# Two 64-token chunks of a recurrent tile kept side by side instead of in masked 128x128 blocks

### What is the reference?

```python
def wkv_scan(S0, r, w, k, v, kk, a):
    def step(S, inp):
        r_t, w_t, k_t, v_t, kk_t, a_t = inp
        sa = jnp.einsum('bhvk,bhk->bhv', S, -kk_t)
        S = (S * w_t[:, :, None, :] + sa[..., None] * (kk_t * a_t)[:, :, None, :]
             + v_t[..., None] * k_t[:, :, None, :])
        return S, jnp.einsum('bhvk,bhk->bhv', S, r_t)
```

### What was edited?

The two chunks' blocks now lie side by side: on partitions 0 to 63 the first chunk, on 64 to 127 the second, each with 64 columns per head, where the 128x128 blocks had 128. Each product of such a block becomes two products of 64x64 corners, one per chunk, and the masks and VectorE and GpSimd operations on the blocks of the inversion get 64 columns per head (256 for four heads instead of 512). The eight masking operations at the start of a tile become four that take two heads each. WT, the block that the chain reads, is produced in two banks and copied in two operations. In `outputs` the gate's products move ahead of the token-by-token products.

```diff
-    strict_up = same & (t < s)
-    incl_up = same & (t <= s)
+    row, col = t % CH, np.arange(CH)[None, :]
+    strict_up, incl_up = row < col, row <= col
...
+        chunks = lambda ti: [slice(ch * CH, ch * CH + min(tiles[ti][1], CH)) for ch in range(2 if ti else 1)]
+        wide = lambda ti: min(tiles[ti][1], CH)
...
                         for i in range(HP):
-                            mm = pe.matmul(ps[0:n, 2 + q, i * n:(i + 1) * n], msk[0:n, 4 * q + i, 0, 0:n], X[0:n, q, i, 0:n],
-                                           start=True, stop=True)
+                            for r in chunks(ti):
+                                mm = pe.matmul(ps[r, 2 + q, i * nw:(i + 1) * nw], msk[r, 4 * q + i, 0, 0:nw], X[r, q, i, 0:nw],
+                                               start=True, stop=True)
                         mm.then_inc(s_T, 1)
...
                         for i in range(HP):
                             if l < len(levels) - 1:
-                                pe.matmul(ps[0:n, 4 + q, i * n:(i + 1) * n], XT[0:n, q, i, 0:n], T1[0:n, q, i, 0:n],
-                                          start=True, stop=True)
-                            mm = pe.matmul(ps[0:n, 6 + q, i * n:(i + 1) * n], T1[0:n, q, i, 0:n], XT[0:n, q, i, 0:n],
-                                           start=True, stop=True)
+                                for r in chunks(ti):
+                                    pe.matmul(ps[r, 4 + q, i * nw:(i + 1) * nw], XT[r, q, i, 0:nw], T1[r, q, i, 0:nw],
+                                              start=True, stop=True)
+                            for r in chunks(ti):
+                                mm = pe.matmul(ps[r, 6 + q, i * nw:(i + 1) * nw], T1[r, q, i, 0:nw], XT[r, q, i, 0:nw],
+                                               start=True, stop=True)
                         mm.then_inc(s_XX, 1)
...
+                mm.then_inc(s_from_state, 1)
+                gate(slice(p0, p0 + P), P, 2, 0)
+                pe.wait_ge(s_from_state, ti)
                 for i in range(HP):
                     for q in range(2):
                         h = 2 * i + q
                         hs = slice(h * DH, (h + 1) * DH)
-                        pe.matmul(ps[:, 6 + q, i * DH:(i + 1) * DH], msk[:, 4 * q + i, 3, :], tok[:, ti % 2, 3, hs],
-                                  start=False, stop=False, skip_group_check=True)
-                        pe.matmul(ps[:, 6 + q, i * DH:(i + 1) * DH], msk[:, 4 * q + i, 1, :], U[:, hs],
-                                  start=False, stop=(i == HP - 1), skip_group_check=True)
-                gate(slice(p0, p0 + P), P, 2, 0)
+                        for r in chunks(ti):
+                            pe.matmul(ps[r, 6 + q, i * DH:(i + 1) * DH], msk[r, 4 * q + i, 3, 0:CH], tok[r, ti % 2, 3, hs],
+                                      start=False, stop=False, skip_group_check=True)
+                        for r in chunks(ti):
+                            mm = pe.matmul(ps[r, 6 + q, i * DH:(i + 1) * DH], msk[r, 4 * q + i, 1, 0:CH], U[r, hs],
+                                           start=False, stop=(i == HP - 1), skip_group_check=True)
+                mm.then_inc(s_Y, 1)
...
-                    act.activation(WT[:, :, :], ps[:, 2, :].rearrange("p (i t) -> p i t", i=HP), ACT.Copy).then_inc(s_UWc, 1)
+                    for ch in range(2):
+                        ins = act.activation(WT[:, :, ch * CH:(ch + 1) * CH], ps[:, WBANK[ch], 0:HP * CH].rearrange("p (i t) -> p i t", i=HP),
+                                             ACT.Copy)
+                    ins.then_inc(s_UWc, 1)
...
-                for at in range(8):
-                    i, q = at // 2, at % 2
-                    dve.wait_ge(s_A, 8 * ti + at + 1)
-                    dve.tensor_tensor(msk[0:n, 4 * q + i, :, 0:n], ps[0:n, 4 + i % 2 * 2 + q, 0:4 * n].rearrange("s (x t) -> s x t", x=4),
-                                      c("mask4")[0:n].rearrange("s (x t) -> s x t", x=4)[:, :, 0:n], ALU.mult).then_inc(s_Am, 1)
+                nw = wide(ti)
+                for at in range(4):
+                    j, q = at // 2, at % 2
+                    dve.wait_ge(s_A, 4 * ti + at + 1)
+                    dve.tensor_tensor(msk[0:n, 4 * q + j:4 * q + j + 3:2, :, 0:nw],
+                                      ps[0:n, 4 + 2 * j + q, :].rearrange("s (i c) -> s i c", i=2)[:, :, 0:4 * nw].rearrange("s i (x t) -> s i x t", x=4),
+                                      c("mask4")[0:n].rearrange("s (x t) -> s x t", x=4)[:, :, 0:nw].unsqueeze(1).broadcast_to([n, 2, 4, nw]),
+                                      ALU.mult).then_inc(s_Am, 1)
```

More of the change, by code:

```diff
@@ L56, in constant_table, with level @@
     t, s = np.arange(P)[:, None], np.arange(P)[None, :]
-    same = (t // CH) == (s // CH)
     parts = {}
     parts["ident"] = (t == s)
-    strict_up = same & (t < s)
-    incl_up = same & (t <= s)
+    row, col = t % CH, np.arange(CH)[None, :]
+    strict_up, incl_up = row < col, row <= col
     parts["mask4"] = np.concatenate([strict_up, incl_up, strict_up, incl_up], 1)
-    def level(l):
-        return (t // (2 * l) == s // (2 * l)) & ((t // l) % 2 == 1) & ((s // l) % 2 == 0)
+    def level(l, i=row, j=col):
+        return (i // (2 * l) == j // (2 * l)) & ((i // l) % 2 == 1) & ((j // l) % 2 == 0)
     parts["first"] = level(1)
-    parts["firstT"] = level(1).T
+    parts["firstT"] = level(1, col, row)
     for l in (2, 4, 8, 16, 32):
@@ L593, in phase_rwkv @@
         lnw, lnb = unused[:, 0:RWW], unused[:, RWW:2 * RWW]
+        WBANK = (2, 5)
         VR = 4
@@ L640, in phase_rwkv @@
         s_A0, s_X = sem("A0"), sem("X")
+        s_from_state = sem("from_state")
         s_XT0 = sem("XT0")
@@ L719, in prepare @@
                     pe.wait_ge(s_S, 2 * ti - 1)
-                for i in range(HP):
-                    if i == 1 and ti:
+                nw = wide(ti)
+                for j in range(2):
+                    if j and ti:
                         pe.wait_ge(s_yc, ti)
[L724 to L733, removed]
+                    for i in (j, j + 2):
+                        for w, src in enumerate((m.bt, m.kt)):
+                            for q in range(2):
+                                rows = slice(q * DH, (q + 1) * DH)
+                                at = 256 * (i // 2) + w * 2 * nw
+                                for r in chunks(ti):
+                                    t = slice(p0 + r.start, p0 + r.stop)
+                                    mm = pe.matmul(ps[r, 4 + 2 * j + q, at:at + 2 * nw].rearrange("s (x t) -> s x t", x=2),
+                                                   src[rows, i, t], m.ar[rows, i, :, t], start=True, stop=True)
+                                if w and i >= 2:
+                                    mm.then_inc(s_A, 1)
+                pe.wait_ge(s_Am, 4 * ti + 1)
                 if ti >= 2:
@@ L738, in prepare @@
                         rows = slice(q * DH, (q + 1) * DH)
-                        mm = pe.matmul(ps[0:n, 4 * q, i * n:(i + 1) * n], m.ar[rows, i, 0, span], m.bt[rows, i, span],
-                                       start=True, stop=True)
+                        for r in chunks(ti):
+                            t = slice(p0 + r.start, p0 + r.stop)
+                            mm = pe.matmul(ps[r, 4 * q, i * nw:(i + 1) * nw], m.ar[rows, i, 0, t], m.bt[rows, i, t],
+                                           start=True, stop=True)
                         if i == HP - 1:
@@ L756, in prepare @@
                             pe.wait_ge(s_XT0, 2 * ti + q + 1)
-                            pe.wait_ge(s_Am, 8 * ti + 8)
+                            pe.wait_ge(s_Am, 4 * ti + 4)
                             if ti >= 2:
@@ L774, in prepare @@
                             h = 2 * (hd % 4) + hd // 4
-                            mm = pe.matmul(ps[0:n, 0, h * DH:(h + 1) * DH], msk[0:n, hd, 2, 0:n],
-                                           tok[0:n, ti % 2, 3, h * DH:(h + 1) * DH], start=True, stop=True)
+                            for r in chunks(ti):
+                                mm = pe.matmul(ps[r, 0, h * DH:(h + 1) * DH], msk[r, hd, 2, 0:nw],
+                                               tok[r, ti % 2, 3, h * DH:(h + 1) * DH], start=True, stop=True)
                         mm.then_inc(s_AV, 1)
@@ L792, in prepare @@
                     h = 2 * i + q
-                    mm = pe.matmul(ps[0:n, 3, h * DH:(h + 1) * DH], XT[0:n, q, i, 0:n], AV[0:n, h * DH:(h + 1) * DH],
-                                   start=True, stop=True)
+                    for r in chunks(ti):
+                        mm = pe.matmul(ps[r, 3, h * DH:(h + 1) * DH], XT[r, q, i, 0:nw], AV[r, h * DH:(h + 1) * DH],
+                                       start=True, stop=True)
                 if ti > 0:
@@ L798, in prepare @@
                             h = 2 * i + q
-                            mm = pe.matmul(ps[q * DH:(q + 1) * DH, 2, i * P:(i + 1) * P], tok[0:n, ti % 2, 0, h * DH:(h + 1) * DH],
```

(50 more changed lines are left out.)

### What does the profiler show before the change?

One profiled execution on the slowest core, in us unless ns is written; L12 is line 12 of the kernel. 1 busy time (PEld: TensorE's weight loads), 2 busy tenths in 40 slices (PEclk: granted clock), 3 DMA queues, 4 the chain that ended last, 5 costly groups with the idle time before them and its releaser, 6 DMA issues.

```text
span 2042.0 us, 21391 instructions
## 1 busy us (share of the span) xinstructions
PE 1734.7 (85%) x6682; PEld 930.8 (46%) x6682; DVE 1449.5 (71%) x3139; ACT 815.5 (40%) x2300; POOL 942.3 (46%) x825
## 2 busy tenths in 40 slices
PE   7996867887787788999788899889899978899786
PEld 5862336667663433446333344434444633336231
DVE  2778635566557688785888778687878688786765
ACT  0121223242322345544454555444554544444442
POOL 3887624555630344444444443344444444444452
PEclk9998967899997899999998999999999999999999
DMA  7453221111215699999999999999999999999996
GB/s 259 159 186 123 63 83 47 53 59 56 63 32 209 281 394 418 414 417 408 400 409 413 396 411 418 404 411 410 405 384 419 404 421 407 421 409 390 422 407 279
DMA packets 103327, 620.95 MB, mean 304 GB/s; under 512 B 12100, under 2 KB 15556, under 8 KB 36272
## 3 DMA queue, kind: packets, MB, share of 16 engines
q0 software_dynamic: 85792, 580.97, 71.1%
q1 hardware_dynamic: 17424, 38.63, 5.2%
HBM read 613.89 MB, written 5.59 MB: 303 GB/s over the span
## 4 chain that ended last, share of the span: by engine, by line
PE 29%; DMA 18%; DVE 14%; ACT 3%; issue 2%; POOL 0%; POOLq 0%; ACTq 0%; DVEq 0%
PE ps L1718 21%; DMA p_ring<-in_peer_uv_dram,p_idx 18%; DVE p_ring L1955 5%; PE ps L1665 4%; PE ps L1641 2%; ACT L1828 1%; ACT p_dg L1834 1%; PE ps L1611 1%; DVE p_work L1929 1%; DVE p_ia L1930 1%; DVE share L1874 1%; DVE p_work L1927 1%; ACT p_wgt L1830 1%; DMA p_ring<-in_peer_uv_dram,p_idr 1%; DVE share L1878 1%
## 5 line engine op out<-in xcount | busy, mean ns | idle before, releaser
L1718 PE MATMUL ps<-p_ring,p_dg 128*128 128x512 f32 x2048 | 971.2, 628 | 155.5 <-ACT p_dg L1834 148.3
L1551 POOL DMA_INDIRECT p_ring<-in_peer_uv_dram,p_idx x512 | 585.1, 1143 | 808.7 <-PE ps L1718 699.9
L1955 DVE CUSTOM_DVE_ANT_0 p_ring<-p_ring,share 128x1024 f32<-128x1024 f32 x512 | 616.5, 1225 | 273.7 <-DMA p_ring<-in_peer_uv_dram,p_idx 269.6
L1718 PEld LDWEIGHTS ps<-p_ring,p_dg 128*128 128x128 f32 x2048 | 397.0, 200 | 692.5 <-issue 433.3
L1828 ACT ACTIVATE p_gel<-p_dot 128x1 f32<-128x1 f32 x512 | 103.2, 202 | 583.5 <-DVE p_dot L1955 582.4
L1834 ACT ACTIVATE p_dg<-table_long,p_wgt 128x128 f32<-128x128 f32 x512 | 205.7, 402 | 16.7
L1830 ACT ACTIVATE p_wgt<-p_gel,p_gate 128x1 f32<-128x1 f32 x512 | 150.8, 295 | 16.6
L275 PE MATMUL ps<-xT,w_ring 128*128 128x268 f32 x448 | 105.7, 400 | 10.5 <-DMA xT<-in_xT_dram 6.4
L1120 POOL TENSOR_TENSOR w_out<-w_out,share 128x512 f32<-128x512 f32 x56 | 71.7, 1280 | 92.4 <-ACT share L1020 91.3
L300 PE MATMUL ps<-w_ring,xT 128*128 128x512 f32 (+1 forms) x224 | 104.9, 624 | 3.8 <-ACT kv L402 3.8
L275 PEld LDWEIGHTS ps<-xT,w_ring 128*128 128x128 f32 x448 | 87.7, 196 | 28.5 <-issue 6.4
(11 more groups left out here) (401 smaller groups left out, 2048.7 us busy)
## 6 DMA issues: line engine op xcount, KB each, us to landing
w_ring<-in_w_in_dram SPq DMA_DIRECT2D x5, 2048.0 KB, 9.0
p_ring<-in_peer_uv_dram,p_idx POOLq DMA_INDIRECT x512, 10.2
w_out<-in_w_out_dram SPq DMA_DIRECT2D x2, 2048.0 KB, 10.9
wq<-in_pk_wq_dram SPq DMA_DIRECT2D x1, 4096.0 KB, 13.6
xT<-in_xT_dram SPq DMA_DIRECT2D x4, 536.0 KB, 6.4
kv<-in_w_in_dram SPq DMA_DIRECT2D x1, 2048.0 KB, 12.5
w_out<-q_rows POOLq DMA_DIRECT2D x8, 256.0 KB, 3.7
share<-in_x_tok_dram SPq DMA_DIRECT2D x4, 512.0 KB
```

The source lines that it names most:

```text
L1551: pool.indirect_dma_start(out=dst, out_offset=None, in_=io[table], in_offset=bass.IndirectOffsetOnAxis(ap=at, axis=0)).then_inc(s_to, 16)
L1718: mm = pe.matmul(acc[:, a, :], dg[:, j % DG, :], Vr[:, j % R, a * 512:(a + 1) * 512], start=(at == 0), stop=(at == SLOTS - 1), skip_group_ ...
L1955: dve.tensor_tensor_reduce(Ur[:, r, :], Ur[:, r, :], x, 1.0, 0.0, ALU.mult, ALU.add, dot[:, j % RC:j % RC + 1]).then_inc(s_dot, 1)
```

### How long did it take before?

| | before |
|---|---|
| median of 3 runs | 2043.5 us (2042.43 to 2051.9) |
| span of the profiled execution | 2042.0 us |
| TensorE busy (PE), 6682 instructions | 1734.7 us, 85% |
| weight loads (PEld), 6682 instructions | 930.8 us, 46% |
| VectorE busy (DVE), 3139 instructions | 1449.5 us, 71% |
| ScalarE busy (ACT) | 815.5 us, 40% |
| GpSimd busy (POOL) | 942.3 us, 46% |
| mean granted TensorE clock | 0.931 of full speed |

### What did the forecast say?

VectorE was taken to become the limit of the inversion levels, at 4.7 us each. Savings of 19 us a tile, 76 us in four, less 6 us for waits, gave 1973 us, 8 times in 10 between 1956 and 1996.

### Faster or slower?

The kernel now needs 2.8% less time.

| | before | after |
|---|---|---|
| median | 2044.7 us (4 runs, 2042.4 to 2051.9) | 1986.5 us (4 runs, 1982.6 to 1989.5) |
| ratio | | 0.9716, 95% interval 0.9687 to 0.9744 |
| span of the profiled execution | 2042.0 us | 1987.4 us |
| recurrence, first to last mark (below) | 302.9 us | 239.5 us |
| PEER, first to last expert row's dot product of the main groups | 1317.9 us | 1330.2 us |

What follows compares the result with a forecast made beforehand.

Steps and rivals of the forecast that it cites:

- the recurrence's gain moves the end: Recurrence: what is saved in its four full tiles should move the kernel's end, because PEER begins only after it.
- two corner products cost half of a block: Inversion levels, TensorE: at 26 ns per 64x64 instruction each pair costs half a block; about 2.7 us per level leave TensorE.
- The feared outcome: Narrow products get no cheaper; 288 more instructions add some 30 us per tile, about 2140 us in all; slower: 0.03.
- VectorE then becomes the limit: Inversion levels: six VectorE operations save 1.6 us, normalisation pieces (about 1.6 us) stay, so VectorE sets 4.7 us per level.
- Two microseconds saved in each of four levels: Inversion levels: 6.65 us falls to 4.7 us, 8 us saved in four levels, and 3 us in the fifth.
- The other terms: Elsewhere per tile: masks 2.5 us, GpSimd's XT operations 3 us, `outputs` and AV products 2.5 us saved; second WT copy costs 0.2.
- 6 for waits: Whole recurrence: 6 us taken off the saving for waits on ScalarE and GpSimd, which still serve sixteen cache pages per tile.

### Why was the prediction right, and where its terms were off?

The prediction was 1973 us, between 1956 and 1996, and the kernel took 1986.5 us, 58 us less than before; a repeat took 1980.25 us against 2050.4 us. The main cause is in the five levels in which each tile's triangular matrices are inverted: each 128x128 product became two 64x64 corner products that together take about half as long (34 ns an instruction and twice as many, against 121 ns), and the VectorE operations between them became half as wide (0.42 us against 0.69 us). Issuing each corner product of the levels twice gave back 28.9 of the 63.4 us by which the recurrence became shorter (302.9 to 239.5 us); widening the VectorE operations to 512 columns gave back 21.8 us; both together gave back 39.3 us. The other 24 us lie in the steps around the levels, which no run separated one from another.

**That the recurrence's gain moves the end: right.** It ended 67.9 us earlier and PEER, the last phase, began 66.8 us earlier (686.8 to 620.0 us).

**That two corner products cost half of a block: right.** The rate was taken from 64x64 products elsewhere in the kernel, 26 ns an instruction; in the levels sixteen took 0.54 us, 34 ns each, against 121 ns for a full one. The Trainium skill bears on this in "TensorEngine Tiling (Array Packing)", Key Properties: different tiles of the array load weights and multiply in parallel. By that rule the two chunks' corners, which lie in different rows and columns of the array, should overlap. The 34 ns are in keeping with it, but no run here issues successive products on one and the same corner, so the overlap is not told apart from the lower cost of a smaller block. The feared outcome, products that get no cheaper when narrower, did not come: the earlier products with 64 moved columns, at 0.12 us, had still used 128 rows and 128 columns of weights. The kernel before also had products with 64 columns of weights and 128 moved columns, those for WT, and sixteen of their instructions took 0.85 us, 53 ns each:

```profile
519.06 0.85 PEld L799 LDWEIGHTS ps<-XT,tok 128*64 128x64 f32 x16
```

So what got cheaper here is the block of weights. The price of the feared outcome was also counted on 288 more instructions a tile; the profile after has 352 (1408 in four tiles).

**That VectorE then becomes the limit: near the truth in three tiles, not in the first.** The step was that the pieces of an earlier tile's normalisation between VectorE's operations stay, so that VectorE sets the level at 4.7 us. In the level of the third tile for which it was worked out, VectorE is busy 5.26 of 5.86 us, and in the level ahead of it 4.37 of 5.09 us: nearly always, if not alone. From the end of one tile's inversion to the end of the next, the three tiles with normalisation took 16.3 us longer in sum with the VectorE operations widened and 19.4 us longer with the products doubled; the second figure is large in either case, because doubled products are long enough to set the pace again. In the first full tile, where nothing stands between the levels, the step failed: a level fell from 6.62 to 4.21 us, more than the 2 us forecast, and VectorE is busy only 2.36 us of it. There the limit is a loop through both engines: the second head group's products, its additions, the next level's first product on it. The corners alone are worth 1.49 us of that level (6.62 us before, 5.13 us with corners and wide VectorE operations), and the narrow VectorE operations another 0.92 us (5.13 to 4.21); while the products were issued twice, narrow operations were worth 0.54 us (7.08 to 6.54).

**Two microseconds saved in each of four levels: too much where the normalisation stands.** Predicted were 4.7 us a level. In the third tile, from first product to first product, 9.55, 6.71, 6.65 and 10.69 us became 6.25, 5.09, 5.86 and 9.64 us: 6.8 us saved instead of 8, and that includes part of what the shorter GpSimd operations ahead of the levels brought. One cause is in the line of the normalisation's bonus term, which reads two tiles of the on-chip memory. The view of that line before, after, and with the products issued twice (min/median/max in ns):

```profile
L1255 DVE TENSOR_TENSOR ysq<-tok,rks x3: 691/692/694, 421.2 to 570.9; 128x512 f32<-128x512 f32 x3
```

```profile
L1281 DVE TENSOR_TENSOR ysq<-tok,rks x3: 1998/2002/2003, 390.6 to 507.4; 128x512 f32<-128x512 f32 x3
```

```profile
L1281 DVE TENSOR_TENSOR ysq<-tok,rks x3: 691/691/692, 406.2 to 537.9; 128x512 f32<-128x512 f32 x3
```

The instruction is unchanged and took 1.3 us longer in each of three tiles. In the timeline after, it lies over an addition of GpSimd, which now meets it, and the level's additions wait behind it:

```profile
449.86 2.00 DVE L1281 TENSOR_TENSOR ysq<-tok,rks 128x512 f32<-128x512 f32 x1
450.03 1.28 POOL L1142 TENSOR_TENSOR w_out<-w_out,share 128x512 f32<-128x512 f32 x1
...
451.90 0.42 DVE L1207 TENSOR_TENSOR X<-ps,X 128x256 f32<-128x256 f32 x1
```

The Trainium skill, "SBUF — State Buffer", section SBUF: two separate sides, has a rule for this: a VectorE operation with two inputs in SBUF, the on-chip memory, and a GpSimd operation that reads SBUF exclude each other for a whole instruction. The traces agree. In both traces of the changed kernel the operation took 1.99 to 2.00 us all six times and ended 0.55 to 0.57 us after the GpSimd addition; in the three traces of the kernel before, and with the products doubled, the VectorE operations widened or both, no GpSimd addition lies over it and it took 0.69 us all eighteen times. Another VectorE operation with two such inputs (`share<-share,eend`, at each tile's start) does the same: in 22 of its 32 instances in the eight traces a GpSimd addition lies over it, and it ended 0.55 to 0.57 us after that addition each time; in the other ten it took 0.69 us. No run moved the addition alone, but the wait is hard to read otherwise. Less the 1.3 us, the level of 5.86 us would be some 4.55 us, near the 4.7 us forecast. In the runs with doubled products or wide operations this loss was absent, so what they gave back is understated by up to 3.9 us. The passage from the fourth to the fifth level fell by 1.05 us in that tile: it runs through the rest of the normalisation, a ScalarE copy and a transposition, which the change does not shorten.

**The other terms: about right.** In the third tile the stretch ahead of the first level fell from 10.11 to 7.43 us, the stretch behind the fifth level's first product from 11.25 to 6.57 us, and from there to the tile's results from 20.14 to 17.32 us; with the levels that is 16.9 us, where 19 us a tile were forecast. The whole recurrence gave 63.4 us (62.1 us in a repeat) where 70 us were predicted, 76 less 6 for waits; the 6 us were not measured by themselves.

**What was not foreseen.** Ahead of the recurrence 3 us were gained: its first mark, the end of the first inversion, stands at 304.1 to 305.8 us in five traces of the changed layout and at 307.3 to 308.8 us in three of the kernel before. The table of masks that is loaded at the start is smaller (1415.5 to 1063.5 KB), which may be the reason; it was not isolated. And in the profiled execution PEER took 12.3 us longer with the same instructions (1330.2 against 1317.9 us). The change is not needed for that: the changed kernel took 1316.6 us there in a repeat, and the kernel before 1325.3 and 1315.6 us in two further traces. How near the 1986.5 us came to the forecast is thus in part a matter of which PEER the executions met.

### What carries over to other kernels?

A block-diagonal 128x128 product of 32-bit floats was worth splitting into its two 64x64 corners even though the instructions double: 68 ns for the pair against 121 ns. What counted in this kernel is the block of weights that each instruction uses, not the columns that it moves alone (0.12 us with 128x128 weights and 64 moved columns, 53 ns with 128x64 weights and 128 moved columns). In the levels the two corners lie in different rows and columns of the array. That this is needed is not shown: a head's two split products for WT share their columns, and 31 such instructions took 0.60 us where sixteen unsplit ones had taken 0.85 us. Where two engines hand the same data back and forth in every step, both lie on the path: narrowing the shorter one was worth 0.54 us a step while the longer one was long, and 0.92 us once it was cut. Doubling an engine's work shows that it can become the limit, not that it was; its busy share in the step tells the two apart. A step that frees one engine also moves unchanged work of another over it, so read the durations of unchanged instructions in the trace after as well.

### What did the runs show of the hardware?

Pairs of 64x64 products on different halves of rows and columns, writing different partitions of the same PSUM bank, issued at 34 ns an instruction, against 121 ns for a 128x128 one.

Two unchanged VectorE operations with two inputs in the on-chip memory each took 0.69 us alone; where a GpSimd addition of 1.3 us lay over one of them, it ended 0.55 to 0.57 us after that addition, in all 28 such instances, and took up to 2.5 us.

PEER's time differs by some 10 us for the same instructions: 1315.6 to 1317.9 us in three of eight traces, 1325.3 to 1330.2 us in five. In the first trace after the change the loss is at one place, some 1150 us into PEER: bursts of 32 products with 8 columns between products of 512 columns. There the granted clock fell to 0.76 on average, between 2.4 and 1.2 GHz, the bursts came every 13.8 us instead of every 10.4 us, and the gathers behind them slowed from 385 to 320 GB/s. Six of the eight traces had 0.73 to 0.83 in that stretch, two of them of the kernel before, and the other two 0.95 and 0.97; one of the six still had the shortest PEER. Which of the two an execution meets was not steered by anything tried here.
